# Projection of an encoder layer: where the rows of x are turned, and when the first ones are loaded

**Trace summary.** The page is one execution under the profiler, slowest core; times in us unless marked ns, Lnnn a source line. Parts: engine busy times, 40 slices in busy tenths (PEclk is TensorE's granted clock), DMA queues, the critical chain, the costliest instruction groups (busy, mean ns, idle before and its releaser), DMA issues. The chain is left out here.

```text
span 3384.9 us, 40168 instructions
## 1 busy us (share of the span) xinstructions
PE 2942.8 (87%) x12196; PEld 1352.3 (40%) x12196; DVE 1813.9 (54%) x3255; ACT 660.3 (20%) x1496; POOL 844.2 (25%) x872
## 2 busy tenths in 40 slices
PE   8999999987799760985999992899999999999990
PEld 3444444446566510552444442333333333334430
DVE  3134133248688787642545546455555555555556
ACT  1011111124489700111111110000000000000006
POOL 1000000003354410421232321333333333333323
PEclk9999999998899985997999996999999999999995
DMA  6110211027444340349333113353446446354238
GB/s 254 50 50 31 81 59 41 38 87 209 162 127 137 117 200 12 112 128 260 105 100 112 75 63 160 101 178 102 127 146 195 128 126 198 75 169 126 60 99 304
DMA packets 167684, 414.95 MB, mean 123 GB/s; under 512 B 17685, under 2 KB 86037, under 8 KB 158757
## 3 DMA queue, kind: packets, MB, share of 16 engines
q1 hardware_dynamic: 127000, 315.89, 27.3%
q0 software_dynamic: 19712, 58.74, 8.8%
q10 hardware_dynamic: 20882, 39.16, 3.1%
HBM read 889.26 MB, written 122.16 MB: 299 GB/s over the span
## 5 line engine op out<-in xcount | busy, mean ns | idle before, releaser
L2238 PE MATMUL bank<-wg,exp_ht 128*64 128x512 f32 x1792 | 396.7, 595 | 18.3 <-DVE exp_ht L2309 17.1
L2238 PE MATMUL bank<-wu,exp_ht 128*64 128x512 f32 x1792 | 396.7, 595 | 5.2 <-issue 5.2
L2251 PE MATMUL bank<-wd,exp_hid_t 128*64 128x512 f32 x1792 | 394.9, 592 | 4.4 <-DVE exp_out L2336 2.9
L2321 DVE STREAM_TRANSPOSE exp_hid_t<-exp_hid 32x128 f32<-32x128 f32 x896 | 360.3, 402 | 13.4
L1689 PE MATMUL bank<-mix_wo,mix_yt 128*128 128x512 f32 x768 | 347.4, 602 | 21.5 <-DMA mix_wr<-in_w_router 13.9
L474 PE MATMUL bank<-w_in,pro_ht 128*128 128x512 f32 x768 | 337.4, 592 | 0.0
L474 PE MATMUL bank<-pro_ht,w_in 128*128 128x512 f32 x768 | 336.4, 594 | 0.9 <-ACT pro_ht L536 0.9
L2205 POOL DMA_INDIRECT v<-exp_out,exp_sink x112 | 160.2, 1431 | 674.2 <-DVE exp_out L2337 390.2
L2316 DVE TENSOR_TENSOR exp_hid<-exp_silu,bank 128x512 f32<-128x512 f32 x56 | 38.5, 687 | 489.5 <-PE bank L2238 489.5
L2238 PEld LDWEIGHTS bank<-wg,exp_ht 128*64 128x64 f32 x1792 | 142.4, 138 | 261.9 <-issue 261.9
L2188 POOL DMA_INDIRECT exp_h<-h,exp_index x224 | 219.4, 979 | 97.8 <-issue 53.9
(11 more groups left out here) (345 smaller groups left out, 3727.1 us busy)
## 6 DMA issues: line engine op xcount, KB each, us to landing
wg<-in_w_gate SPq DMA_DIRECT2D x112, 2048.0 KB
wu<-in_w_up SPq DMA_DIRECT2D x112, 2048.0 KB
wd<-in_w_down SPq DMA_DIRECT2D x112, 2048.0 KB
ada_wt<-in_w_ada SPq DMA_DIRECT2D x8, 2048.0 KB, 10.5
pro_xt<-in_x SPq DMA_DIRECT2D x6, 2048.0 KB, 9.8
mix_xt<-in_x SPq DMA_DIRECT2D x6, 2048.0 KB, 8.1
v<-mix_kept_v ACTq DMA_DIRECT2D x24, 512.0 KB, 2.6
h<-mix_h ACTq DMA_DIRECT2D x24, 512.0 KB, 3.5
```

The source lines that it names most:

```text
L2238: mul = pe.matmul(bank[rows, :], ht[:, j, k, rows], of[:, s, k * DE:(k + 1) * DE], start=k == 0, stop=k == KT - 1)
L2251: mul = pe.matmul(bank[rows, :], hid_t[:, j, k, rows], wd[:, s, k * D + q * WIDE:k * D + (q + 1) * WIDE], start=k == 0, stop=k == KD - 1)
L2321: square = dve.transpose(hid_t[to * SQ:(to + 1) * SQ, j, :, of * SQ:(of + 1) * SQ], f[of * SQ:(of + 1) * SQ])
```

**Old kernel.**

| what | value |
|---|---|
| median of 3 runs | 3385.27 us (3385.11 to 3385.87) |
| the profiled execution's own time | 3386.7 us |
| span of its trace | 3384.9 us |
| TensorE busy, 100 to 700 us | all of the time, granted clock 1.00 |
| VectorE busy, 100 to 700 us | 24 to 40 of each 100 us |
| ScalarE busy, 100 to 700 us | 11 to 17 of each 100 us |
| DMA share, 0 to 40 us / 40 to 60 us | 0.95 / 0.91 |
| last piece of `w_ada` multiplied from | 26.08 us |
| scale and shift ready | 29.04 us |
| 128x32 weight loads of the modulation's products | 8 in 0.20 us |

**Reference program.**

```python
c_act = jax.nn.silu(c)
mod = c_act @ w_ada[i] + b_ada[i]
sh1, sc1, g1, sh2, sc2, g2 = [m[:, None, :] for m in jnp.split(mod, 6, axis=-1)]
h = x * (1.0 + sc1) + sh1
proj = h @ w_in[i]                    # 1024 -> 512 (z) + 1024 (xbc) + 16 (dt) + 512 (u)
z, xbc, dt_raw, u = jnp.split(proj, [...], axis=-1)
# xbc goes through a depthwise convolution of 5 taps and silu, then the SSD mixer;
# u goes to the S5 mixer; then w_out, layer norm, a mixture of experts, layer norm
```

**Patch.** Tiles 1 to 5 of `x` are loaded by quadrants: 256 columns to each group of 32 partitions. VectorE turns them in 32x32 squares straight into `ht`, two column slices per instruction and four instructions per tile, after product 7 of the tile before. ScalarE then applies scale and shift in place after products 9 to 12. TensorE turns only tile 0, by 32-column products with the identity; these stand between the modulation's products, and `x` of tile 0 is loaded ahead of `w_ada`. VectorE copies these turned slices to `raw`, from which ScalarE modulates them; the first product waits slice by slice. The columns of `w_in`'s contraction are put in the same order on the host.

```diff
+        TURN_AT = CO
 ...
+                    if m == 0:
+                        sp.dma_start(x0, x[0:WIDE, :].rearrange("(a p) n -> p a n", p=P)).then_inc(x0_here, 16)
+                        return
+                    if m == 1:
+                        sp.wait_ge(x0_turned, KT)
+                    else:
+                        sp.wait_ge(x_turned, KT + (m - 1) * KT // PART)
+                    for b in range(QUADS):
+                        own = slice(b * D // QUADS, (b + 1) * D // QUADS)
+                        sp.dma_start(xt[b * SQ:(b + 1) * SQ], x[m * WIDE:(m + 1) * WIDE, own].rearrange("(g q) n -> q g n", q=SQ)).then_inc(x_here, 16)
 ...
+                load_x(0)
                 for k in range(ADA):
                     load_ada(k)
 ...
-                load_x(0)
                 for q, (lo, hi) in enumerate(W_PARTS):
 ...
-                def modulate(m, k):                              # VectorE
-                    s = of_seq(m)
-                    dve.wait_ge(transposed, m * KT + k + 1)
-                    dve.tensor_scalar(ht[:, m % 2, k, :], turned[k % 2][:, :], scale[:, s, k:k + 1], shift[:, s, k:k + 1],
-                                      ALU.mult, ALU.add).then_inc(h_ready, 1)
+                def turn(m, n):                                  # VectorE
+                    if n == 0:
+                        dve.wait_ge(x_here, m * 16 * QUADS)
+                        if m >= 2:
+                            dve.wait_ge(product, (m - 1) * OUTS)
+                    ks = slice(n * PART, (n + 1) * PART)
+                    dve.transpose(ht[:, m % 2, ks, :].rearrange("p k (g q) -> p g k q", q=SQ),
+                                  xt[:].rearrange("p g (k i) -> p g k i", i=SQ)[:, :, ks, :]).then_inc(x_turned, 1)
 ...
+                for k in range(KT):                              # VectorE, ahead of make_tables
+                    dve.wait_ge(x0_turned, k + 1)
+                    dve.tensor_copy(raw[:, k, HALO:HALO + WIDE], turned[k % 2][:, :]).then_inc(x_turned, 1)
                 make_tables(dve)
 ...
+                def turn_first(k):                               # TensorE
+                    if k >= 2:
+                        pe.wait_ge(x_turned, k - 1)
+                    for a in range(TPW):
+                        for b in range(QUADS):
+                            own = slice(b * D // QUADS + k * SQ, b * D // QUADS + (k + 1) * SQ)
+                            tr = pe.matmul(turned[k % 2][b * SQ:(b + 1) * SQ, a * P:(a + 1) * P], x0[:, a, own], C.ident[:], start=True, stop=True)
+                    tr.then_inc(x0_turned, 1)
+                    for k in range(2):                           # in modulations, ahead of its products
+                        turn_first(k)
 ...
                         mul.then_inc(ada_mm, 1)
+                        for j in (2 + k * 2, 3 + k * 2):
+                            if j < KT:
+                                turn_first(j)
 ...
-                def turn(m, k):                                  # TensorE
-                    if k == 0:
-                        pe.wait_ge(x_here, m * 16 + 16)
-                        if m >= 3:
-                            pe.wait_ge(unit_kept, (m - 2) * UNITS)
-                    pe.wait_ge(h_ready, m * KT + max(k - 1, 0))
-                    for a in range(TPW):
-                        tr = pe.transpose(turned[k % 2][:, a * P:(a + 1) * P], xt[:, a, k::KT], C.ident[:])
-                    tr.then_inc(transposed, 1)
 ...
-                    pe.wait_ge(h_ready, (m + 1) * KT)
+                    if m:
+                        pe.wait_ge(h_ready, (m + 1) * KT)
 ...
+                            if m == 0 and o == 0:
+                                pe.wait_ge(h_ready, k + 1)
 ...
-                        if m < LAST and turn_at(m) <= o < turn_at(m) + KT:
-                            turn(m + 1, o - turn_at(m))
 ...
+                def modulate(m, n):                              # ScalarE
+                    s = of_seq(m)
+                    act.wait_ge(x_turned, KT + (m - 1) * KT // PART + n + 1 if m else (n + 1) * PART)
+                    for k in range(n * PART, (n + 1) * PART):
+                        of = ht[:, m % 2, k, :] if m else raw[:, k, HALO:HALO + WIDE]
+                        act.activation(ht[:, m % 2, k, :], of, ACT.Identity, scale=scale[:, s, k:k + 1],
+                                       bias=shift[:, s, k:k + 1]).then_inc(h_ready, 1)
 ...
+                        if m < LAST and TURN_AT < o <= TURN_AT + KT // PART:
+                            modulate(m + 1, o - TURN_AT - 1)
```

More of the change, by code:

```diff
@@ L208, in project @@
     ADA, DT32 = 4, 32
+    XG, PART = WIDE // SQ, 2
     x, conv_w, conv_b = A["x"], A["conv_w"], A["conv_b"]
-    w_ada, w_in_dram = A["w_ada"][0].rearrange("(p k) n -> p k n", p=P), A["w_in"][0].rearrange("(p k) n -> p k n", p=P)
+    w_ada, w_in_dram = A["w_ada"][0].rearrange("(p k) n -> p k n", p=P), A["w_in"]
     W_PARTS = ((XBC0, XBC0 + SSD), (XBC0 + SSD, DT0 + DT32), (Z0, Z0 + SSD), (DT0 + DT32, IN_COLS))
@@ L214, in project @@
         w = C.w_in
-        xt = sb("xt", [P, TPW, D])
+        xt = sb("xt", [P, XG, D // QUADS])
+        x0 = xt[:].rearrange("p g n -> p (g n)").rearrange("p (a n) -> p a n", a=TPW)
         ht = sb("ht", [P, 2, KT, WIDE])
@@ L238, in project @@
         part_of = lambda o: 0 if o < 4 else 1 if o < CT else 2 if o < CT + TPW else 3
-        turn_at = lambda m: 6 if m == 0 else 1
+        TURN_AT = CO
         DT_AT = 4
-        transposed, h_ready, product, evicted = (S(n) for n in ("transposed", "h_ready", "product", "evicted"))
+        x0_here, x0_turned = S("x0_here"), S("x0_turned")
+        x_turned, h_ready, product, evicted = (S(n) for n in ("x_turned", "h_ready", "product", "evicted"))
         dt_mm, dt_part, dt_back, dt_kept, picked = (S(n) for n in ("dt_mm", "dt_part", "dt_back", "dt_kept", "picked"))
@@ L258, in load_x @@
                 def load_x(m):
-                    if m:
-                        sp.wait_ge(transposed, m * KT)
-                    sp.dma_start(xt[:], x[m * WIDE:(m + 1) * WIDE, :].rearrange("(a p) n -> p a n", p=P)).then_inc(x_here, 16)
+                    if m == 0:
[8 more added lines that the diff above has]
+                        sp.dma_start(xt[b * SQ:(b + 1) * SQ], x[m * WIDE:(m + 1) * WIDE, own].rearrange("(g q) n -> q g n", q=SQ)).then_inc(x_here, 16)
                 def store_channels(m):
@@ L369, in _ @@
                     dve.tensor_tensor(pick[:], pick[:], C.ident[:, q * DT32:q * DT32 + 2 * HEADS], ALU.add).then_inc(picked, 1)
+                dve.wait_ge(cleared, 1)
+                for k in range(KT):
+                    dve.wait_ge(x0_turned, k + 1)
+                    dve.tensor_copy(raw[:, k, HALO:HALO + WIDE], turned[k % 2][:, :]).then_inc(x_turned, 1)
                 make_tables(dve)
-                dve.wait_ge(mod_ready, 4)
                 dve.wait_ge(w_here, 32)
-                dve.wait_ge(cleared, 1)
                 for m in range(NWIDE):
-                    for o in range(turn_at(m) + KT):
-                        if m < LAST and o >= turn_at(m):
-                            modulate(m + 1, o - turn_at(m))
+                    for o in range(TURN_AT + KT // PART):
+                        if m < LAST and o >= TURN_AT:
+                            turn(m + 1, o - TURN_AT)
                         if o == DT_AT + 2:
@@ L396, in _ @@
             def _(pe):
+                def turn_first(k):
[6 more added lines that the diff above has]
+                    tr.then_inc(x0_turned, 1)
                 def modulations():
-                    pe.wait_ge(made, MADE)
+                    for k in range(2):
+                        turn_first(k)
                     pe.wait_ge(bias_here, 16)
-                    columns = lambda a, j: a.rearrange("p (c q k) -> p c q k", c=2, k=KT)[:, j // 2, :, j % 2 * 4:j % 2 * 4 + 4]
+                    columns = lambda a, j: a.rearrange("p (c b k i) -> p c k b i", c=2, b=QUADS, k=KT)[:, j // 2, j % 2 * 4:j % 2 * 4 + 4]
+                    rows_of = lambda j: ada_bank[j * DT32:(j + 1) * DT32, :].rearrange("p (k b i) -> p k b i", k=4, b=QUADS)
                     for j in range(4):
-                        pe.matmul(ada_bank[j * DT32:(j + 1) * DT32, :].rearrange("p (q k) -> p q k", k=4), C.ones[0:1, 0:DT32], columns(ada_bias, j),
-                                  start=True, stop=False)
+                        pe.matmul(rows_of(j), C.ones[0:1, 0:DT32], columns(ada_bias, j), start=True, stop=False)
                     pe.wait_ge(c_ready, 1)
@@ L408, in modulations @@
                         for j in range(4):
-                            mul = pe.matmul(ada_bank[j * DT32:(j + 1) * DT32, :].rearrange("p (q k) -> p q k", k=4), ada_cs[:, k, :],
-                                            columns(ada_w[:, k % ADA], j), start=False, stop=k == KT - 1)
```

(28 more changed lines are left out.)

**Predicted.** The prediction took TensorE's work to bound the projection and DMA to set the pace at the head. Its terms, 18.0 + 2.4 = 20.4 us, taken from 3385.3 gave 3364.9 us; it expected 3365 us, between 3358 and 3371.

**Effect.** The kernel needs nearly the same time, 0.38% less.

The changed kernel takes 3373.57 us (median of 6 runs, 3369.67 to 3376.78); the kernel before takes 3386.12 us beside it (6 runs, 3385.11 to 3390.01). The ratio is 0.9962, with a 95% interval of 0.9949 to 0.9975: 12.55 us less, about 0.4%. The forecast was 3365 us with 3358 to 3371 as its range: the direction was right, the gain was 8 us too large, and the time lies outside the range. The profiled execution took 3376.78 us, with a span of 3375.0 us against 3384.9.

The account below looks back on a forecast made before the run.

Parts of the forecast that it names:

- The main cause of the outcome: Projection, tiles 1 to 5: 40 turns at 0.45 us each leave TensorE, saving 18.0 us.
- The work that took their place: Projection: VectorE's transposes (8.2 us per tile) and ScalarE's eight activations of 0.8 us stay hidden behind TensorE's products.
- price of 2.05 us per transpose: Projection, VectorE: each of a tile's four transposes costs the same as the expert stage's of that size, together 8.2 us.
- The way to the other side: Head: tile 0's 256 passes take 61 us, first product some 45 us late, 3412 us; slower was given 0.03.
- The head: "2.4 us": Before tile 0's products: DMA sets the pace and the first product starts near 36.5 instead of 38.97 us, saving 2.4 us.
- the landing of the first part of `w_in`: Head: the queue carries the same bytes before it, so it lands about when it did, near 36.3 us.
- the 31.2 us that the forecast's sum gives: Head: 31.20 us was a time read around tile 0's load; 5.1 us for 2 MB puts w_in near 36.3 us.
- the step from an earlier start to a gain: Head: the first product's start, near 36.5 instead of 38.97 us, was counted in full as 2.4 us gained.
- Later stages only shift: Behind the projection: later stages only move earlier, so they add nothing to the sum of 20.4 us.

Follow-up runs that it names:

- 11.35 us (second): Changed kernel and kernel before, both unchanged, run side by side once more: 3378.14 us against 3389.49 us, ratio 0.9967.
- two variants: Changed kernel with small products keeping TensorE at work until w_in lands, 3376.99 us; changed kernel with its old head put back, 3370.48 us.

**Why the prediction was wrong in size.**

**The main cause of the outcome was forecast rightly.** TensorE is busy without a gap from 100 to 700 us, so taking 40 turns of `x` off it had to shorten the projection. The forecast was 40 x 0.45 = 18.0 us, from products that followed every 7.31 us with a turn and 6.86 us without. The small products for `dt` stand at the same place in every tile; between those of the first and of the last tile there were 593.6 us before and 575.9 us after, 17.7 us less. With the 40 turns put back on TensorE as work that nothing reads, 17.4 us came back. At the projection's end 16.6 us were left; 0.7 us of the difference is the last tile, where TensorE now waits 2.0 us for ScalarE instead of 1.3.

**The work that took their place was hidden, as forecast.** VectorE's four transposes per tile took 4.6 us, ScalarE's modulation 0.8 us per slice, and TensorE waited for neither. The forecast's price of 2.05 us per transpose, from the expert stage's instruction of the same size, was too high, which did no harm: here one took 1.21 us. The way to the other side that the forecast named, tile 0's 256 passes one after another at 0.24 us each, didn't come: a quarter of them took 3.64 us at first and 1.93 us later, and all were done by 24 us.

**The head: "2.4 us" was forecast, nothing was gained.** The head is the stretch up to tile 0's first products. Two steps failed in it. The first is the landing of the first part of `w_in`, which TensorE waited for: the forecast put it near 36.3 us and the product near 36.5; the product started at 37.66 us instead of 38.97. The last piece of `w_ada` was multiplied from 32.27 us, not from the 31.2 us that the forecast's sum gives, and `w_in` came 5.4 us behind it, not 5.1; why the same bytes came later isn't shown. The second is the step from an earlier start to a gain, which took for granted that the first products last as long as before. The dt products, 64 passes on, started at 67.0 us instead of 66.6. With the turns of tile 0 moved into the modulation, TensorE had little to do from 34 us until `w_in` landed, its granted clock was at 0.50 from about 34 to 41 us, and the first 64 passes took 29.42 us, not 27.73. With small products in that gap the clock stayed at 1.00, the 64 passes took 27.73 us and the dt products started at 65.3 us: the clock is shown as the cause of these 1.7 us. In the kernel before, tile 0's turns stood in this place and ran ahead of the first product; the clock rose from 0.50 to 1.00 during them. The Trainium skill ("TensorE: Matmul & The Clock Gate", section "Part 4: PE-mode transpose") says that transposes don't engage the full clock as products do; this trace differs, since between 31.2 and 38.1 us TensorE ran only transposes and the clock went from 0.50 (33 to 35 us) to 0.98 (35 to 37 us). The measurement decides.

Even the 1.6 us that the small products won were gone at the projection's end: in the last tile TensorE waits for ScalarE, and in that run the clock fell there, so that 16 passes took 8.61 us instead of 7.03. In all other traces the dt products of tile 0 started at 66.6, 67.0 and 67.3 us with the old head (the 67.0 is of the run that kept only VectorE's turns), and at 66.8, 67.0, 68.2 and 68.6 us with the new one. The rearranged head is worth nothing in these traces.

**"Later stages only shift" was the larger miss.** This step put the change behind the projection at nothing. From the projection's last transpose to the end the kernel before took 2632.9 and 2632.2 us in its two traces, the changed kernel 2639.6 and 2639.0 us, with the code of those stages unchanged. By the medians the loss is nearer 4 us: the projection gained 16.6 and 15.7 us in the traces, the whole kernel 12.55 and 11.35 (an estimate from these numbers). It doesn't come from the earlier start: with the 40 turns put back the projection ended at 752.5 us, as before, and that kernel still took 3399.8 us against 3391.6 of the kernel before.

Part of the loss is where VectorE's instructions lie. Its stream, waits counted, became eight instructions shorter, and the loops of the S5 carry took 149.7 us instead of 148.5, about 0.1 us more in each pass of the first loop and 0.02 us in each of the second. With eight tiny memsets to fill the gap they took 148.5 us again, while all other streams stayed as changed. So the places in VectorE's stream are shown as the cause of 1.2 us there; the whole stretch with the carry went from 151.2 and 151.4 us to 153.0 and 152.7 and back to 151.2. The Trainium skill ("Runtime: NRT & Kernel Launch", section "Instruction fetch mechanics") says that an engine fetches its instructions ahead in blocks of fixed size, and that a taken branch can break this; that would fit a loss that recurs in each pass, but no run here shows where a block begins.

The rest stays open. The S5 outputs, the next stage, took 175.4 and 176.1 us before, 177.6 and 178.5 after, and 177.7 with the memsets, which gave nothing back there. Another 2 to 3 us lie ahead of the carry, where single traces differ by as much: 440.5 us in the run with small products, 443.1 and 442.9 in the changed kernel, 441.1 and 439.9 before. Behind the S5 outputs nothing was lost. The kernel with the 40 turns put back lost more in its one trace, 2650.9 us behind the projection; why isn't known. The other engines' streams, semaphores and the clock were not told apart in these stretches.

**The sum.** The forecast was 18.0 + 2.4 + 0 = 20.4 us. In the first pair of traces it is 17.7 us for the turns, -0.4 for the head, -0.7 for the last tile and -6.7 behind the projection: 9.9 us, which is 3384.9 - 3375.0. Over all runs the gain is 12.55 us (first comparison) and 11.35 us (second). The range of 13 us was too narrow for a program whose runs spread over 7 us and whose other stages can answer a change by several us.

**What to carry to other kernels.**

Work taken off an engine that doesn't wait was won here at its measured price: read the period between neighbouring instructions with and without it, and multiply (18.0 us forecast, 17.7 measured). Work moved out of a gap in front of a busy stretch isn't free of consequences: here TensorE entered the stretch at the lower clock, and the first passes started 0.85 us apart instead of 0.43. Small products in the gap gave that time back in tile 0, though not at the projection's end. And when a change of a fraction of a percent is forecast, the later stages of the same code belong in the range with a few us either way.

**What the runs showed of the hardware that was not expected.**

- A 128x1024 float32 transpose on VectorE took 1.21 us in the projection and 2.05 us in the expert stage. The access patterns and the neighbours differ; no run shows which of them sets the time.
- The 32-column turns of tile 0 followed each other closely: 64 passes (two slices) took 1.93 us at full clock, 0.03 us per pass.
- The loads of `x` by quadrants ran at about 200 GB/s (52 to 62 us), where loads across 128 partitions ran at 388 to 406 GB/s in the kernel before (46 to 54 and 26 to 31 us). Fewer partitions per load and shorter pieces of a row came together here, and the runs don't separate them. It cost nothing: TensorE waited for no load of `x` from 60 us on.
- A wait of 2 us in the last tile was followed by passes at full clock in the changed kernel and partly at half clock in two variants whose timing differed by under 2 us: 7.03 against 8.61 and 8.34 us for the same 16 passes.
- A loop's time can depend on how many instructions stand ahead of it in its engine's stream: with eight fewer the S5 carry took 149.7 us, with eight one-column memsets in their place 148.5.
